# A gated feed-forward with a three-tap convolution: later up products of 512 columns in single banks, with two edge columns carried by VectorE

### What is the reference?

```python
D_MODEL = 1024; SEQ = 4096; D_FF = 2816; CONV_W = 3

def _conv_gated_mlp(h, w_up, conv_w, conv_b, w_down):
    hid = h @ w_up                                  # 4096 x 5632
    c = hid.shape[-1]
    hid = lax.conv_general_dilated(                 # along the sequence, each channel by itself
        hid, conv_w.reshape(CONV_W, 1, c), window_strides=(1,),
        padding=((CONV_W // 2, CONV_W // 2),),
        dimension_numbers=('NWC', 'WIO', 'NWC'), feature_group_count=c) + conv_b
    a, b = jnp.split(hid, 2, axis=-1)
    return (jax.nn.gelu(a) * b) @ w_down

    h2 = _rmsnorm(x, g_pre_ffn)
    x = x + _rmsnorm(_conv_gated_mlp(h2, w_up, conv_w, conv_b, w_down), g_post_ffn)
```

### What was edited?

The first tile keeps its two halves of 258 columns; VectorE now also copies the last two columns of each block's product to `carry`. In tiles 1 to 7 a step's up product is one series of 8 matmuls of 512 columns in one bank, over columns 2 to 513 of HB, that is, hid[n+1] for every position n of the tile. ScalarE's first operation takes tap 2 in place of tap 0. VectorE adds tap 1 over 511 columns and tap 0 over 510 columns of the same bank, shifted by one and two; it then adds the two edge columns that this leaves out from `edge`, and copies the last two columns of the bank to `carry` for the next tile. `edges` works out `edge` for all 44 blocks, in four operations on VectorE at the start of a tile. The four banks of the later tiles now hold four steps instead of two. Counts of semaphores follow (`cv_done`: three signals of VectorE a step in the first tile, four in the later ones).

```diff
@@ -200,6 +200,9 @@
             gpostffn = sb2("gpostffn", [128, D])
             wu10 = sb2("WUP10", [128, 8, 512], BF16)
             WDN = sb2("WDN", [128, NJ, D], BF16)
+            edge = sb2("edge", [128, 2 * NJ, 2])
+            carry = sb2("carry", [128, 2 * NJ, 2])
+            mid = sb2("mid", [128, 2 * NJ])
             HB = [HB0, HB1]
             WUP = [{**wu_a, 4: wu4, 10: wu10}[g] for g in range(11)]
             yt = [junk[n][:].bitcast(F32) for n in range(2)]
...
@@ -316,13 +319,15 @@
                     return banks[6 + P % 2]
                 return banks[4 + 2 * ((P + 1) % 2)]
 
-            def up_pair(K):
-                return pairs[K % 3 if K < STEPS else K % 2]
-
             def up_free(K):
                 if K < STEPS:
                     return K - 3
-                return K - 2
+                if K < STEPS + 4:
+                    return STEPS - 2 + (K - STEPS) // 2
+                return K - 4
+
+            def cv_done(K):
+                return 3 * min(K, STEPS) + 4 * max(K - STEPS, 0)
 
             def hb_dst(g):
                 t, c = divmod(g, 4)
...
@@ -704,14 +709,20 @@
                     if j == 0:
                         e.wait_ge(d_up[UPG[ch // 4]], 16 * UPG.count(UPG[ch // 4]))
                     if up_free(K) >= 0:
-                        e.wait_ge(f_cv, 2 * up_free(K) + 2)
+                        e.wait_ge(f_cv, cv_done(up_free(K) + 1))
                     else:
                         e.wait_ge(*last[2 * K])
                         e.wait_ge(*last[2 * K + 1])
-                    for t in range(2):
+                    w = WUP[ch // 4][:, :, (ch % 4) * 128:(ch % 4) * 128 + 128]
+                    if j == 0:
+                        for t in range(2):
+                            for kb in range(8):
+                                ins = e.matmul(pairs[K % 3][:, t * 512:t * 512 + 258], lhsT=w[:, kb, :],
+                                               rhs=HB[0][:, kb, t * 256:t * 256 + 258], start=(kb == 0), stop=(kb == 7))
+                    else:
                         for kb in range(8):
-                            ins = e.matmul(up_pair(K)[:, t * 512:t * 512 + 258], lhsT=WUP[ch // 4][:, kb, (ch % 4) * 128:(ch % 4) * 128 + 128],
-                                           rhs=HB[j % 2][:, kb, t * 256:t * 256 + 258], start=(kb == 0), stop=(kb == 7))
+                            ins = e.matmul(banks[K % 4], lhsT=w[:, kb, :], rhs=HB[j % 2][:, kb, 2:514], start=(kb == 0),
+                                           stop=(kb == 7))
                     ins.then_inc(f_up, 1)
 
                 def down(P, s):
...
@@ -722,9 +733,8 @@
                             e.wait_ge(f_y, 2 * (d - 2) + 2)
                         e.wait_ge(f_hb, min(FRONT0 + P, NC2))
                         if d == 0:
-                            e.wait_ge(f_cv, 2 * (STEPS - 3) + 2)
-                            e.wait_ge(d_dn[0], 16)
-                            e.wait_ge(d_dn[1], 16)
+                            e.wait_ge(f_cv, cv_done(STEPS - 2))
+                            e.wait_ge(d_dn, 32)
                     e.wait_ge(f_act, NJ * j + 2 * s + 2)
                     for jj in (2 * s, 2 * s + 1):
                         q = slot[j, jj, d % 4][0]
...
@@ -1066,11 +1076,15 @@
                             elif K == 0:
                                 e.wait_ge(v_m2, 8 * NST)
                                 e.wait_ge(d_c2, 32)
-                            act(out=acc[2 * (p % 2) + half][:], in_=up_pair(K)[:].rearrange("p (t n) -> p t n", t=2)[:, :, 0:256],
-                                func=AF.Identity, bias=cb[:, ch:ch + 1], scale=cw[:, ch, 0:1])._wait_ge(f_up, K + 1).then_inc(f_acc, 1)
+                            if j == 0:
+                                u, tap = pairs[K % 3][:].rearrange("p (t n) -> p t n", t=2)[:, :, 0:256], 0
+                            else:
+                                u, tap = banks[K % 4].rearrange("p (t n) -> p t n", t=2), 2
+                            act(out=acc[2 * (p % 2) + half][:], in_=u, func=AF.Identity, bias=cb[:, ch:ch + 1],
+                                scale=cw[:, ch, tap:tap + 1])._wait_ge(f_up, K + 1).then_inc(f_acc, 1)
                             if half == 1:
                                 a = acc[2 * (p % 2)]
-                                act(out=a[:], in_=a[:], func=AF.Gelu_apprx_tanh)._wait_ge(f_cv, 2 * K).then_inc(f_ga, 1)
+                                act(out=a[:], in_=a[:], func=AF.Gelu_apprx_tanh)._wait_ge(f_cv, cv_done(K)).then_inc(f_ga, 1)
                         if s == 1 + late(P) and front_of(P) is not None:
                             square2(front_of(P))
                         if s == 3 + late(P) and front_of(P) is not None:
...
@@ -1291,6 +1305,14 @@
                     if j == NST - 1:
                         halos(0)
 
+                def edges(j):
+                    e.wait_ge(f_cv, cv_done(STEPS * j))
+                    tt(out=edge[:, :, 0], in0=carry[:, :, 0], in1=cw[:, :, 0], op=ALU.mult)
+                    tt(out=edge[:, :, 1], in0=carry[:, :, 1], in1=cw[:, :, 0], op=ALU.mult)
+                    tt(out=mid[:], in0=carry[:, :, 1], in1=cw[:, :, 1], op=ALU.mult).then_inc(f_e, 1)
+                    tt(out=edge[:, :, 0], in0=edge[:, :, 0], in1=mid[:], op=ALU.add)._wait_ge(f_e, 2 * j - 1).then_inc(f_e, 1)
+                    e.wait_ge(f_e, 2 * j)
+
                 e.wait_ge(d_c2, 32)
                 e.wait_ge(v_m2, 8 * NST)
                 e.wait_ge(p_ro, 8 * NST)
...
@@ -1309,14 +1331,25 @@
                             i, half = divmod(k, 2)
                             ch = half * NJ + i
                             a = acc[2 * ((NJ * j + i) % 2) + half]
-                            u = up_pair(K)[:].rearrange("p (t n) -> p t n", t=2)
-                            for tap in (1, 2):
-                                if tap == 1:
-                                    e.wait_ge(f_acc, K + 1)
-                                else:
-                                    e.wait_ge(f_cv, 2 * K + 1)
-                                stt(out=a[:], in0=u[:, :, tap:tap + 256], scalar=cw[:, ch, tap:tap + 1], in1=a[:],
-                                    op0=ALU.mult, op1=ALU.add).then_inc(f_cv, 1)
+                            n0 = cv_done(K)
+                            if j == 0:
+                                u = pairs[K % 3][:].rearrange("p (t n) -> p t n", t=2)
+                                stt(out=a[:], in0=u[:, :, 1:257], scalar=cw[:, ch, 1:2], in1=a[:], op0=ALU.mult,
+                                    op1=ALU.add)._wait_ge(f_acc, K + 1).then_inc(f_cv, 1)
+                                stt(out=a[:], in0=u[:, :, 2:258], scalar=cw[:, ch, 2:3], in1=a[:], op0=ALU.mult,
+                                    op1=ALU.add)._wait_ge(f_cv, n0 + 1).then_inc(f_cv, 1)
+                                e.tensor_copy(out=carry[:, ch, :], in_=u[:, 1, 256:258]).then_inc(f_cv, 1)
+                            else:
+                                if k == 0:
+                                    edges(j)
+                                u, a = banks[K % 4], a[:].rearrange("p t n -> p (t n)")
+                                stt(out=a[:, 1:512], in0=u[:, 0:511], scalar=cw[:, ch, 1:2], in1=a[:, 1:512], op0=ALU.mult,
+                                    op1=ALU.add)._wait_ge(f_acc, K + 1).then_inc(f_cv, 1)
+                                e.wait_ge(f_cv, n0 + 1)
+                                stt(out=a[:, 2:512], in0=u[:, 0:510], scalar=cw[:, ch, 0:1], in1=a[:, 2:512], op0=ALU.mult,
+                                    op1=ALU.add).then_inc(f_cv, 1)
+                                tt(out=a[:, 0:2], in0=a[:, 0:2], in1=edge[:, ch, :], op=ALU.add).then_inc(f_cv, 1)
+                                e.tensor_copy(out=carry[:, ch, :], in_=u[:, 510:512]).then_inc(f_cv, 1)
                         d = final_of(P)
                         if s == 1 and d is not None:
                             if d == 0:
...
@@ -1501,7 +1534,7 @@
                             p = NJ * j + i
                             if half == 1:
                                 e.wait_ge(f_ga, p + 1)
-                                e.wait_ge(f_cv, 2 * K + 2)
+                                e.wait_ge(f_cv, cv_done(K + 1))
                                 if K == 1:
                                     e.wait_ge(p_wo, 8 * NST)
                                     e.wait_ge(v_x1, 8 * NST)
```

More of the change, by code:

```diff
@@ L254, in build_nc @@
             d_gp, d_xg = sem("d_gp"), sem("d_xg")
-            d_up, d_dn = sems("d_up", 6), sems("d_dn", 2)
+            d_up, d_dn = sems("d_up", 6), sem("d_dn")
             f_ht, f_up, f_dn = sem("f_ht"), sem("f_up"), sem("f_dn")
@@ L258, in build_nc @@
             f_hb, f_halo, f_cp, f_cv, f_y = sem("f_hb"), sem("f_halo"), sem("f_cp"), sem("f_cv"), sem("f_y")
-            f_act, f_xa, f_fs, f_ds = sem("f_act"), sem("f_xa"), sem("f_fs"), sem("f_ds")
```

(3 more changed lines are left out.)

### Where does the old version spend its time?

The page is one execution under the profiler, slowest core; times in us unless marked ns, Lnnn a source line. Parts: engine busy times, 40 slices in busy tenths (PEclk is TensorE's granted clock), DMA queues, the critical chain, the costliest instruction groups (busy, mean ns, idle before and its releaser), DMA issues.

```text
span 2347.2 us, 41073 instructions; the slowest of 8 cores (2301.2 to 2347.2 us)
## 1 busy us (share of the span) xinstructions
PE 2228.3 (95%) x14069; PEld 1330.1 (57%) x14069; DVE 1348.2 (57%) x2219; ACT 964.0 (41%) x1673; POOL 950.2 (40%) x1641
## 2 busy tenths in 40 slices
PE   3988997899999999999999997999999999999998
PEld 1444443354454545454444566777777777777774
DVE  1655573373746565474746466666666666666662
ACT  2655532142323424142423445555544444444442
POOL 2443451252434343352424243444444444444443
PEclk8997888899999999999999998999999999999999
DMA  9999899979796877869546592011111111111112
GB/s 183 235 247 250 179 153 170 266 210 224 242 236 243 203 247 201 250 205 247 214 157 245 201 308 90 23 54 54 53 55 55 55 55 55 55 55 46 40 43 81
DMA packets 109847, 362.86 MB, mean 155 GB/s; under 512 B 9552, under 2 KB 43472, under 8 KB 87888
## 3 DMA queue, kind: packets, MB, share of 16 engines
q1 hardware_dynamic: 75408, 321.93, 41.9%
q0 software_dynamic: 34240, 38.31, 13.4%
HBM read 333.23 MB, written 95.16 MB: 183 GB/s over the span
## 4 chain that ended last, share of the span: by engine, by line
PE 80%; DMA 8%; DVE 3%; another core or an unknown queue 3%; POOL 2%; issue 2%; SPq 1%; ACT 1%; DVEq 0%; POOLq 0%; ACTq 0%
PE pb L671 25%; PE pb L713 23%; PE pb L664 15%; PE pb L732 13%; DMA sg<-x 2%; DMA T<-w_in 2%; DMA wblk<-w_in 1%; DMA xb<-x_scr 1%; PE pb L678 1%; DVE acc L1318 1%; PE pb L685 1%; DMA uT<-x 1%; DMA wbuf<-wblk 1%; DVE R L1122 1%
## 5 line engine op out<-in xcount | busy, mean ns | idle before, releaser
L1318 DVE SCALAR_TENSOR_TENSOR acc<-pb,cw,acc 128x512 f32<-128x512 f32 x704 | 525.1, 750 | 327.2 <-ACT acc L1069 288.8
L713 PE MATMUL pb<-HB,WUP 128*128 128x258 bf16 x5632 | 674.0, 273 | 16.4 <-DVE acc L1318 15.8
L713 PEld LDWEIGHTS pb<-HB,WUP 128*128 128x128 bf16 x5632 | 547.2, 97 | 159.1 <-issue 23.8
L671 PE MATMUL pb<-hT,wbuf 128*128 128x512 bf16 x2304 | 532.4, 381 | 0.0
L1514 POOL TENSOR_TENSOR actT<-acc 128x128 bf16<-128x128 f32 x704 | 298.9, 456 | 498.3 <-DVE acc L1318 481.8
L1069 ACT ACTIVATE acc<-pb,cb,cw 128x512 f32<-128x512 f32 x352 | 272.9, 776 | 411.6 <-PE pb L713 411.5
L732 PE MATMUL pb<-WDN,actT 128*128 128x512 bf16 x1408 | 354.3, 379 | 0.0
L671 PEld LDWEIGHTS pb<-hT,wbuf 128*128 128x128 bf16 x2304 | 220.0, 98 | 235.2 <-issue 11.9
L732 PEld LDWEIGHTS pb<-WDN,actT 128*128 128x128 bf16 x1408 | 136.5, 98 | 100.6 <-issue 0.2
L1481 POOL TENSOR_TENSOR sg<-tmp 128x512 bf16<-128x512 f32 x64 | 80.9, 1264 | 237.5 <-DVE tmp L1286 237.5
L1122 DVE SCALAR_TENSOR_TENSOR R<-R,dc,pb 128x256 f32<-128x256 f32 x240 | 100.5, 476 | 103.5 <-PE pb L685 103.2
(11 more groups left out here) (147 smaller groups left out, 2504.9 us busy)
## 6 DMA issues: line engine op xcount, KB each, us to landing
wbuf<-wblk SPq DMA_DIRECT2D x131, 1024.0 KB, 8.7
xb<-x_scr SPq DMA_DIRECT2D x62, 512.0 KB, 4.0
out<-xb SPq DMA_DIRECT2D x32, 512.0 KB, 2.7
sg<-x SPq DMA_DIRECT2D x22, 512.0 KB, 13.0
wup_b<-w_up POOLq DMA_DIRECT2D x11, 1024.0 KB, 24.5
WUP<-wup_b SPq DMA_DIRECT2D x11, 1024.0 KB, 14.9
xr<-x SPq DMA_DIRECT2D x16, 512.0 KB, 9.6
yr<-x SPq DMA_DIRECT2D x16, 512.0 KB, 12.6
```

The lines of the kernel that those rows point to most:

```text
L671: ins = e.matmul(bank(*key), lhsT=w[:, kb, (b % 4) * 128:(b % 4) * 128 + 128], rhs=rhs[:, kb, :], start=(kb == 0), stop=(kb == 7))
L713: ins = e.matmul(up_pair(K)[:, t * 512:t * 512 + 258], lhsT=WUP[ch // 4][:, kb, (ch % 4) * 128:(ch % 4) * 128 + 128], rhs=HB[j % 2][:, kb, ...
L1318: stt(out=a[:], in0=u[:, :, tap:tap + 256], scalar=cw[:, ch, tap:tap + 1], in1=a[:], op0=ALU.mult, op1=ALU.add).then_inc(f_cv, 1)
```

### What were the times without the change?

| what | value |
|---|---|
| median time | 2328.53 us |
| the profiled execution's own time | 2348.77 us |
| its span, on the slowest core (core 6) | 2347.2 us |
| spans of the eight cores | 2301.2 to 2347.2 us |
| TensorE busy in it | 2228.3 us (95%) |
| VectorE busy | 1348.2 us (57%) |
| ScalarE busy | 964.0 us (41%) |
| GpSimd busy | 950.2 us (40%) |
| chain that ended last, TensorE's share | 80% |
| chain, up products of the feed-forward (L713) | 23% |
| chain, down products (L732) | 13% |

### What was predicted before the run?

TensorE was taken to set the pace in the later tiles, where shorter up products save 10.5 us, while VectorE's copy costs 3 us in the first tile: 2328.5 - 10.5 + 3 = 2321 us, range 2308 to 2337.

### What happened to the run time?

Change in run time: -0.47%.

The changed kernel takes 2318.41 us where the kernel before takes 2328.31 us. The ratio is 0.9953, with a 95% interval of 0.9939 to 0.9967: faster by 0.47%, or 2328.3 x 0.0047 = 10.9 us. The two times are medians over all 20 runs of each kernel, while the ratio compares fast runs alone and leaves out those in which the cores of a die had a lower granted clock, so it is not the 0.9957 that the medians give.

The account below looks back on a forecast made before the run.

Parts of the forecast that it names:

- The sum: Whole kernel: 2328.5 us, less 10.5 in the later tiles, plus 3 in the first tile, gives 2321 us.
- The term for the up product: Tiles 1 to 7: up product falls from 1.76 to 1.72 us, saving 9 to 12 us over 308 steps.
- The deeper ring of banks can return nothing there: Later tiles: TensorE runs without a gap, busy 139.88 of 140 us, so four steps of banks gain nothing.
- In tiles 1 to 7 it stays hidden: VectorE, with the edge add and carry copy, needs 2.1 to 2.3 us a step, below 2.59, costing no time.
- The price of the edge work: VectorE, later tiles: edge add and carry copy cost 0.2 us each, sometimes more beside a busy GpSimd.
- The first tile: VectorE reaches 1.75 to 1.9 us a step against TensorE's 1.76; 44 steps lose 0 to 6 us, taken as 3.
- The way to a slower kernel: All tiles: small operations of 0.45 us or more make VectorE set the pace, about 2375 us; slower by over 2%: 0.05.

### Why was the prediction right, and where its account was not?

**The sum.** 2321 us was forecast and 2318.4 measured. The main cause of the gain is shorter up products on a TensorE that is hardly ever idle there, and the change keeps it only because its deeper ring of banks hides the added work of VectorE. A step of the later tiles went from 2.6232 to 2.6000 us, 7.2 us over 308 steps. With the same columns made in 16 matmuls of 256 instead of 8 of 512 the later tiles took 813.45 us instead of 810.37, so about 3.1 us come from half the matmuls and the other 4.1 from the 32 columns a step no longer computed. That the total came so near is in part luck. The forecast was a gain of 10.5 us in the later tiles, all from shorter up products, and a loss of 3 us in the first tile. Measured were 10.0 us in the later tiles, of which 2.8 are a wait that the forecast put at nothing, and a gain of about 1.2 us in the first tile. The stated range, 2308 to 2337 us, would also have held no change at all.

**The term for the up product** (9 to 12 us) was too large. It came from rounded rows: 0.86 us for four matmuls of 512 columns gave 1.72 us for eight, and the trace after shows 1.74. A difference of 0.04 us between rows of 0.01 us resolution, times 308, is uncertain by some 3 us to begin with; 59 periods measured over some 154 us give 0.0232 us a step, or 7.2 us.

**"The deeper ring of banks can return nothing there" was the step that failed.** It was read from a stretch of the chain with only TensorE in it and from 139.88 of 140 us busy. But on every second step in which TensorE also makes transposes ScalarE was held by a normalisation of 1.15 us, VectorE's taps came late, and TensorE waited 0.22 us (once 0.57) for its banks: 2.8 us in the later tiles, in eleven steps. The changed kernel has no such wait. With two banks in turn instead of four, and VectorE's edge work (edge adds, carry copies, edge products) left out, it came back, at 0.17 us a time, and the later tiles took 812.2 instead of 810.4 us.

**"In tiles 1 to 7 it stays hidden"**, said of VectorE's edge work, was right for the changed kernel and for the wrong reason. Without that work the later tiles took 810.4 us, the same as with it. The prediction argued from VectorE's mean load, which fits in a step. The load is not what decides: with two banks VectorE needed 99 of 140 us, and still the later tiles took 822.0 us, 9.8 more than without the edge work and 11.6 more than with four banks, because TensorE waited where VectorE was late for a moment. Of the 11.6 us on core 6, 6.5 fell on eleven steps with transposes and 3.6 on the second steps of the tiles, behind the edge products. With four banks an up product waits for the taps of four steps earlier instead of two. So the deeper ring, put at zero, is worth 11.6 us beside the edge work, more than the whole gain; with two banks the kernel measured 0.9988 of the time before (0.9956 to 1.0021).

**The price of the edge work** was put at 0.2 us for each of two operations, 0.4 a step and more. The records show 0.18 and 0.15 us, but they overlap with their neighbours: over the later tiles of core 6 VectorE's busy time is 583.4 us with the edge work and 520.0 us without it. Of the 63.4 us between them the edge products at the starts of the tiles take 12.6 by their records, which leaves some 51 us over 308 steps, or 0.17 us a step for both operations together.

**The first tile** was to lose 3 us, because VectorE was put at 1.75 to 1.9 us a step there, 0.15 to 0.3 of it for the copy. It gained about 1.2. The copy itself costs about 1 us there: without it the tile took some 87 us on six of eight cores, against 87.8 with it and 89.0 in the kernel before. A pair of taps and a copy follow each other every 1.51 us in the busiest part of the tile (four starts of the first tap: 1416.78, 1418.29, 1419.80, 1421.31 us), so VectorE stays under TensorE's 1.76. A pair without a copy already took 1.52 us in the kernel before, and takes 1.45 us in the changed kernel with the copy left out: in this tile the change also moved the wait between the two taps from an instruction of its own onto the second tap, which now starts 0.77 to 0.78 us after the first. That pays for the copy wherever VectorE is catching up, and is the likely source of the 2 us that outweigh it; no run put the old wait back, so this is argued and not shown.

**The way to a slower kernel** that was named, two small operations of 0.45 us each or more that set the pace of every step, did not come about. The edge add did take about 0.77 us on one step in about 58 us, ten times between 1500 and 2060 us, and up to 1.13, while the copy from PSUM never took more than 0.155. All sixteen long ones of core 6 lie beside GpSimd's long adds `xb<-xb,junk` and none of the 292 short ones does, but no run took GpSimd's adds away. The slower kernel that did exist was a nearer one: the same change on two banks.

### What carries over to other kernels?

Where one engine is busy nearly all the time, look at the few steps that are longer than the rest before calling a deeper ring of buffers worthless: a wait of 0.22 us on 11 of 308 steps hardly shows in busy shares (139.88 of 140 us), and it stood in the weight load's row as "issue". When work is moved to an engine that hands buffers back, it is not only that engine's mean load that must fit but also its worst lateness, and the ring has to cover it; change and ring should be priced together. A small gain times hundreds of steps is to be read from several periods, not from rounded durations.

### What did the runs show of the hardware that was not expected?

A two-column operation of VectorE behind a long one is recorded with 0.15 us, but the next operation starts 0.06 to 0.07 us after it does, as at the edge add and the copy in the timeline of the changed kernel, core 6:

```profile
1706.05 0.15 DVE L1351 TENSOR_TENSOR acc<-acc,edge 128x2 f32<-128x2 f32 x1
1706.12 0.15 DVE L1352 COPY carry<-pb 128x2 f32<-128x2 f32 x1
```

The edge add, with two inputs in SBUF, was at times five times as long and more, the copy from PSUM never:

```profile
L1351 DVE TENSOR_TENSOR acc<-acc,edge x308: 148/152/1131, 1468.5 to 2276.3; 128x2 f32<-128x2 f32 x154
...
L1352 DVE COPY carry<-pb x308: 145/152/155, 1468.6 to 2276.4; 128x2 f32<-128x2 f32 x154
```

These are min, median and max in ns. Sixteen of the 308 edge adds took over 0.7 us. Each of them starts beside one of GpSimd's adds `xb<-xb,junk`, two of which come in a row, and ends within 0.03 us of the end of the first; here it is the one at 1710.63 us, beside two adds of 1710.11 to 1711.37 and 1711.34 to 1712.60 us:

```profile
1710.11 2.49 POOL L1556 TENSOR_TENSOR xb<-xb,junk 128x512 f32<-128x512 f32 x2
1710.63 0.76 DVE L1351 TENSOR_TENSOR acc<-acc,edge 128x2 f32<-128x2 f32 x1
```

None of the other 292 lies beside such an add. The Trainium skill, "GPSIMD Engine Reference", section "1. Specifications", says that GpSimd shares its SBUF interfaces with VectorE and that VectorE's instructions with two SBUF inputs contend with it; the trace agrees, with up to 1.131 us for the edge add and at most 0.155 us for the copy, though no run took GpSimd's work away.
